# mLSTM stage: rows of running maxima spread by broadcast loads, first head's preparation moved under the projection, last head's gating moved into the attention

## The edit

- The row of minus the running maximum of each head and direction comes by a load from DRAM that writes it to all 128 partitions: into `E` itself for head 0, into `nb` for the others. The selecting matrix, its input and its products on TensorE are gone, and so is the PSUM that they took.
- The columns (`colsA`, `colsB`) are written from PSUM to their place by ScalarE, without the way through DRAM; the decays are taken from where the projection left them.
- After tile (11, 0), and before the projection's last one, (11, 1), head 0 gets its decays, masks, exponentials, key transposes and weighted keys. The values are loaded once the decays have been spread on TensorE. The memory map is laid out anew for it (not shown), since these tiles must not lie on what the projection still reads. One staging tile order changes with it.
- The loads of the queries and of the other tiles still wait for TensorE's end of the projection. The zeroing of the first state waits for the store of the last projection tile, on VectorE, as before.
- The transposes of the last head are made on TensorE after the attention's second scores; VectorE gates that head after its second maximum, and its wait for the last store comes at step 7. GpSimd issues the first attention loads once TensorE has finished the outputs, no longer waiting for ScalarE and VectorE.

```diff
--- before.py
+++ after.py
@@ -273,9 +273,6 @@
             step(prep)
             step(prep)
             step(rest)
-    yield
-    for _ in norm_heads(M_HEADS - 1):
-        pass
 
 
...
@@ -283,8 +280,8 @@
 P1_ORDER = [("v", 2 * (b - 4) + half) for b, half in V_ORDER] + [("qk", i) for i in range(8)]
 P2_ORDER = [("qk", 0), ("qk", 1), ("qk", 2), ("qk", 3), ("v", 5), ("qk", 4)]
 P1B_ORDER = [("tile", 12, 0), ("tile", 6, 0), ("tile", 6, 1), ("gates", 0, 0), ("tile", 7, 0), ("tile", 7, 1), ("tile", 8, 0),
-             ("tile", 8, 1), ("tile", 9, 0), ("rows", 0, 0), ("tile", 9, 1), ("cols", 0, 0), ("tile", 10, 0), ("cols", 1, 0),
-             ("tile", 10, 1), ("tile", 11, 0), ("tile", 11, 1)]
+             ("tile", 8, 1), ("tile", 9, 0), ("rows", 0, 0), ("tile", 9, 1), ("tile", 10, 0),
+             ("tile", 10, 1), ("masks", 0, 0), ("tile", 11, 0), ("tile", 11, 1)]
 
 
...
@@ -1113,40 +1113,46 @@
                         gemm(key, mm_, KT, whi, wlo, hi, lo, staged, key, width=256 if b < 12 else P, block_end=end)
                     step(pending)
                     step(rows)
+                    if b == 11 and mm_ == 0:
+                        while rows:
+                            step(rows)
+                        ml_early()
                 if b == 6:
                     while pending:
                         step(pending)
                     here("PE", "proj1b")
                     rows.append(rows_turn(m))
-            while rows:
-                step(rows)
             here("PE", "mlstm")
+
+        def ml_keys(pr):
+            m = t.ml
+            p = ps.take(e, ("ml k", pr), ml_act, "k", pr)
+            e.wait_ge(*ml_qk[2 + pr].at(2 + pr))
+            for c in range(ST):
+                mm = e.transpose(p.full[:, c * P:(c + 1) * P], m.qk[2 + pr][:, c * P:(c + 1) * P], ident)
+            mm.then_inc(*ml_pe.mark("k", pr))
+
+        def ml_early():
+
+            ml_keys(0)
+            p = ps.take(e, ("ml dec",), ml_dve, "dec")
+            e.wait_ge(*ml_const.at("tabs"))
+            e.wait_ge(*ml_dve.at("decays"))
+            mm = e.matmul(p.full[:, 0:ROWS * ST], t.ml.mats[0:ROWS, 0:P], t.proj1.dex[:].rearrange("p a b -> p (a b)"),
+                          start=True, stop=True)
+            mm.then_inc(*ml_pe.mark("dec"))
 
         def ml_prepare(h):
             m = t.ml
             i, pr, lo = h % 2, h // 2, 64 * (h % 2)
             part = slice(lo, lo + 64)
             qt, kt = m.qk[pr], m.qk[2 + pr]
+            if h == 2:
+                ml_keys(1)
             if h % 2 == 0:
-                p = ps.take(e, ("ml k", pr), ml_act, "k", pr)
-                e.wait_ge(*ml_qk[2 + pr].at(2 + pr))
-                for c in range(ST):
-                    mm = e.transpose(p.full[:, c * P:(c + 1) * P], kt[:, c * P:(c + 1) * P], ident)
-                mm.then_inc(*ml_pe.mark("k", pr))
                 yield
             for dr in range(2):
-                p = ps.take(e, ("ml M", h, dr), ml_dve, "E", h, dr)
-                e.wait_ge(*ml_const.at("tabs"))
-                hd = dr * 4 + h
-                for hf in range(2):
-                    mm = e.matmul(p.half[hf], m.sel[:, hd * P:(hd + 1) * P], m.nm[:, hf * HALF:(hf + 1) * HALF],
-                                  start=True, stop=True)
-                mm.then_inc(*ml_pe.mark("M", h, dr))
                 yield
-            if h == 0:
-                p = ps.take(e, ("ml dec",), ml_dve, "dec")
-                mm = e.matmul(p.full[:, 0:ROWS * ST], m.mats[0:ROWS, 0:P], m.dex[:], start=True, stop=True)
-                mm.then_inc(*ml_pe.mark("dec"))
             for j0 in (0, 4):
                 for dr in range(2):
...
@@ -1255,9 +1262,12 @@
                 if u < n:
                     scores(u)
                 if u == 1:
+                    for _ in early:
+                        pass
                     p_t = ps.take(e, (name, "t"), num_lo, name, n - 1, 1)
                 if u == 3:
-                    p_o = ps.take(e, (name, "o"), res_done, name, n // 4 - 1)
+                    emptied = (name, "o"), res_done, name, n // 4 - 1
+                    p_o = ps.take_at(e, ps.place["ml o", M_HEADS - 1], *emptied) if early else ps.take(e, *emptied)
                 if 1 <= u < n + 1:
                     turn_over(u - 1)
                 if u >= 3:
@@ -1455,10 +1465,10 @@
 
         ffn(1)
         proj1()
-        for _ in ml_order(ml_prepare, ml_outputs, ml_norm):
-            here("PE", "ml early")
+        ml_order(ml_prepare, ml_outputs, ml_norm)
+        here("PE", "ml early")
         here("PE", "attn1")
-        attention("attn1", "mix1", lambda h: h, t.mix1.at, True)
+        attention("attn1", "mix1", lambda h: h, t.mix1.at, True, ml_norm(M_HEADS - 1))
         out_proj(t.mix1, "mix1", "attn1", ("out1",), 4, [4, 5, 6, 0, 1, 2, 3, 7], "mix")
         ffn(2)
...
@@ -1670,8 +1680,8 @@
             yield
             for n in range(2):
                 e.wait_ge(*ml_pe.at("rows", n))
-                out = st.room(e)
-                e.activation(out, ps.of[("rows", n)].full, ACT.Identity).then_inc(*staged.mark("rows", n))
+                e.activation((t.ml.colsA, t.ml.colsB)[n][:].rearrange("p a b -> p (a b)"), ps.of[("rows", n)].full,
+                             ACT.Identity).then_inc(*staged.mark("rows", n))
                 yield
 
...
@@ -1711,29 +1721,39 @@
                     e.activation(out, ps.of[key].full, ACT.Sigmoid if b in (10, 11) else ACT.Identity,
                                  scale=M_QK ** -0.5 if b == 9 else 1.0,
                                  bias=vc("gate_bias") if b == 12 else 0.0).then_inc(*staged.mark(key))
+                    if b == 11 and m_ == 0:
+                        while rows:
+                            step(rows)
+                        for dr in range(2):
+                            ml_decay(0, dr)
+                        ml_keys(0)
                 if b == 6:
                     while pending:
                         step(pending)
                     rope_drained(m)
                     rows.append(rows_work(m, st))
-            while rows:
-                step(rows)
             fence("mlstm")
             for j in range(st.n - 2, st.n):
                 e.wait_ge(*st_stored[j % 2].at("p1b", j))
-            e.wait_ge(*rows_stored.at("all"))
+
+        def ml_keys(pr):
+            e.wait_ge(*ml_pe.at("k", pr))
+            e.activation(t.ml.ktok[:, :, pr * P:(pr + 1) * P], ps.of[("ml k", pr)].full.rearrange("p (c k) -> p c k", c=ST),
+                         ACT.Identity).then_inc(*ml_act.mark("k", pr))
+
+        def ml_decay(h, dr):
+            E = t.ml.E[h % 2][dr]
+            e.wait_ge(*ml_masked.at(h, dr))
+            e.activation(E[:], E[:], ACT.Exp).then_inc(*ml_act.mark("E", h, dr))
 
         def ml_prepare(h):
-            m = t.ml
-            i, pr = h % 2, h // 2
             if h % 2 == 0:
-                e.wait_ge(*ml_pe.at("k", pr))
-                e.activation(m.ktok[:, :, pr * P:(pr + 1) * P], ps.of[("ml k", pr)].full.rearrange("p (c k) -> p c k", c=ST),
-                             ACT.Identity).then_inc(*ml_act.mark("k", pr))
+                if h:
+                    ml_keys(h // 2)
                 yield
             for dr in range(2):
-                e.wait_ge(*ml_masked.at(h, dr))
-                e.activation(m.E[i][dr][:], m.E[i][dr][:], ACT.Exp).then_inc(*ml_act.mark("E", h, dr))
+                if h:
+                    ml_decay(h, dr)
                 yield
             for _ in range(5):
...
@@ -2373,16 +2399,46 @@
                         e.wait_ge(*hi_stored[j % 2].at(m.name, j))
                         e.wait_ge(*lo_stored[j % 2].at(m.name, j))
                     rows.append(rows_work(m))
-            while rows:
-                step(rows)
             fence("mlstm")
-            for j in range(13, 15):
+            for j in range(11, 13):
                 e.wait_ge(*st_stored[j % 2].at("p1b", j))
-            e.wait_ge(*rows_stored.at("all"))
+            e.memset(t.ml.C[:, :, 0, :], 0.0).then_inc(*ml_dve.mark("zero C"))
+
+        def ml_decay(h, dr):
+
+            m, row, E = t.ml, 32 * dr + h, t.ml.E[h % 2][dr]
+            if h == 0:
+                e.wait_ge(*minus_M_in[dr].at(0))
+                e.wait_ge(*staged.at("rows", 0))
+            else:
+                e.wait_ge(*minus_M_in[2 + dr].at(h))
+            if h >= 2:
+                e.wait_ge(*ml_pe.at("l", h - 2, dr, 4))
+            e.tensor_tensor(E[:], (m.nb[dr] if h else E)[:], m.colsA[:, :, row:row + 1].to_broadcast([P, ST, P]),
+                            ALU.add).then_inc(*ml_dve.mark("E", h, dr))
+
+        def ml_weighted(h):
             m = t.ml
+            e.wait_ge(*ml_act.at("k", h // 2))
+            for dr in range(2):
+                row = 32 * dr + h
+                if h:
+                    e.wait_ge(*ml_pe.at("kv", h - 1, 4, dr))
+                e.tensor_tensor(m.kw[dr][:], m.ktok[:, :, h * 64:(h + 1) * 64],
```

(142 more changed lines are left out.)

40 lines of the change are left out of this document (15 added, 25 removed).

## What the kernel has to compute

```python
def mlstm_scan(q, k, v, log_i, log_f):
    ...
    def step(carry, inp):
        C, n, m = carry
        q_c, k_c, v_c, li, lf = inp
        b = jnp.cumsum(lf, axis=-1)
        a_inter = b + m[..., None]
        d = jnp.where(tril, b[..., :, None] - b[..., None, :] + li[..., None, :], NEG_INF)
        m_t = jnp.maximum(a_inter, jnp.max(d, axis=-1))
        w_inter = jnp.exp(a_inter - m_t)
        s = jnp.exp(d - m_t[..., None]) * jnp.einsum('bhtd,bhsd->bhts', q_c, k_c)
        num = (w_inter[..., None] * jnp.einsum('bhvd,bhtd->bhtv', C, q_c)
               + jnp.einsum('bhts,bhsv->bhtv', s, v_c))
        den = w_inter * jnp.einsum('bhd,bhtd->bht', n, q_c) + jnp.sum(s, axis=-1)
        h = num / jnp.maximum(jnp.abs(den), jnp.exp(-m_t))[..., None]
        ...
        decay = jnp.exp(b_end + m - m_new)
        wg = jnp.exp(g - m_new[..., None])
        C_new = decay[..., None, None] * C + jnp.einsum('bhs,bhsv,bhsd->bhvd', wg, v_c, k_c)
...
    hm = bidirectional_mlstm(...)
    hm = rms_norm(hm.transpose(0, 2, 1, 3), g_mh.reshape(M_HEADS, M_V_DIM))
    hm = (hm * jax.nn.sigmoid(mo.reshape(B, S, M_HEADS, M_V_DIM))).reshape(B, S, M_HEADS * M_V_DIM)
    ...
    ha = dilated_attention(qa, ka, heads(av, A_HEADS))
    ...
    return jnp.concatenate([hm, ha], axis=-1).astype(h.dtype) @ w_out
```

## The kernel as it stood

| | |
|---|---|
| time, median of 3 runs | 3489.07 us (3488.34 to 3489.13) |
| profiled execution, its own time | 3495.66 us |
| its span | 3493.9 us |
| TensorE busy | 3294.1 us (94%) |
| VectorE busy | 2086.9 us (60%) |
| ScalarE busy | 1300.4 us (37%) |
| GpSimd busy | 401.6 us (11%) |

### Profiler output for the unedited kernel

One profiled execution on the slowest core, in us unless ns is written; L12 is line 12 of the kernel. 1 busy time (PEld: TensorE's weight loads), 2 busy tenths in 40 slices (PEclk: granted clock), 3 DMA queues, 4 the chain that ended last, 5 costly groups with the idle time before them and its releaser, 6 DMA issues. The chain is left out here.

```text
span 3493.9 us, 39565 instructions
## 1 busy us (share of the span) xinstructions
PE 3294.1 (94%) x16038; PEld 2695.6 (77%) x16038; DVE 2086.9 (60%) x2663; ACT 1300.4 (37%) x1874; POOL 401.6 (11%) x508
## 2 busy tenths in 40 slices
PE   6999999999998779999999999889989999998998
PEld 3788888878786668878888888767878787786887
DVE  7555555554843879755565555653259886325886
ACT  4222222232331148533222222452137754224772
POOL 0000000021011112110100001001001200100120
PEclk8999999999998779999999999989999999999999
DMA  4222222226344068511322222214434212444321
GB/s 195 89 93 73 91 79 85 87 71 110 127 164 168 25 89 92 95 49 62 108 85 85 85 85 85 70 59 143 116 73 67 58 37 86 133 115 77 63 58 61
DMA packets 136965, 313.46 MB, mean 90 GB/s; under 512 B 55144, under 2 KB 72332, under 8 KB 125776
## 3 DMA queue, kind: packets, MB, share of 16 engines
q1 hardware_dynamic: 74240, 210.80, 19.1%
q0 software_dynamic: 62544, 100.14, 13.4%
HBM read 258.71 MB, written 52.19 MB: 89 GB/s over the span
## 5 line engine op out<-in xcount | busy, mean ns | idle before, releaser
L2040 DVE TENSOR_TENSOR w_lo<-w_raw,w_hi 128x1024 fp32r<-128x1024 f32 (+1 forms) x131 | 219.2, 1673 | 339.0 <-ACT w_hi L1478 339.0
L833 PE MATMUL psum<-a_hi,w_hi 128*128 128x512 f32 x704 | 276.7, 393 | 5.2 <-DVE a_lo L2162 3.8
L833 PE MATMUL psum<-a_lo,w_hi 128*128 128x512 f32 x704 | 275.4, 391 | 0.0
L833 PE MATMUL psum<-a_hi,w_lo 128*128 128x512 f32 x704 | 275.3, 391 | 0.0
L1234 PEld LDWEIGHTS psum<-mats,attn_num 128*128 128x128 f32 x1536 | 169.3, 144 | 121.8 <-ACT attn_num L1802 92.0
L2534 DVE TENSOR_TENSOR attn_tl<-psum,attn_th 128x512 fp32r<-128x512 f32 x384 | 247.4, 683 | 21.7 <-ACT attn_th L1793 18.4
L1234 PE MATMUL psum<-mats,attn_num 128*128 128x128 f32 x1536 | 215.1, 284 | 45.1 <-ACT attn_num L1802 34.9
L1793 ACT ACTIVATE attn_th<-psum 128x512 fp32r<-128x512 f32 x384 | 209.8, 597 | 126.5 <-PE psum L1234 117.4
L2230 DVE SCALAR_TENSOR_TENSOR x<-psum,cols,x 128x1024 f32<-128x1024 f32 x144 | 184.3, 1282 | 94.1 <-PE psum L833 94.0
L1478 ACT ACTIVATE w_hi<-w_raw 128x1024 fp32r<-128x1024 f32 (+1 forms) x131 | 183.8, 1403 | 142.4 <-PE psum L833 39.6
L2528 DVE TENSOR_REDUCE attn_sm<-psum 128x1 f32<-128x1024 f32 x128 | 155.8, 1219 | 30.2 <-PE psum L1224 30.0
(11 more groups left out here) (569 smaller groups left out, 8455.0 us busy)
## 6 DMA issues: line engine op xcount, KB each, us to landing
w_raw<-in_w_ada SPq DMA_DIRECT2D x52, 1024.0 KB, 4.9
w_raw<-in_w_gu SPq DMA_DIRECT2D x44, 1024.0 KB, 5.0
w_raw<-in_w_in SPq DMA_DIRECT2D x34, 1024.0 KB, 5.0
w_raw<-in_w_down SPq DMA_DIRECT2D x22, 1024.0 KB, 4.9
w_raw<-in_w_out SPq DMA_DIRECT2D x12, 1024.0 KB, 8.9
qk_hi_scratch<-p_out_hi POOLq DMA_DIRECT2D x18, 512.0 KB, 3.0
qk_lo_scratch<-p_out_lo POOLq DMA_DIRECT2D x18, 512.0 KB, 3.8
w_early<-in_w_ada SPq DMA_DIRECT2D x8, 1024.0 KB, 18.1
```

The source lines that it names most:

```text
L833: mm = e.matmul(bank, a[:, k * width + m * P:k * width + (m + 1) * P], b(k, h), start=(ends[0] and k == order[0] and i == 0), stop=(ends[1 ...
L2040: e.tensor_tensor(like(src, lo), src, like(src, hi.bitcast(F32)), ALU.subtract).then_inc(*w_done.mark(n, part))
```

## Measured

Change in run time: -0.24%.

The changed kernel takes 3480.45 us (median of 14 runs, 3476.55 to 3483.83) against 3488.70 us (median of 14 runs) for the kernel before: ratio 0.9976, interval 0.9967 to 0.9984. It is faster, by 8.3 us instead of the 29 us forecast, and outside the range of 3450 to 3472 us. In two later sessions, on two chips, the changed kernel took 3480.75 and 3479.31 us against 3493.19 and 3495.78 us: ratios 0.9960 (0.9946 to 0.9974) and 0.9955 (0.9941 to 0.9969).

What follows compares the result with a forecast made beforehand. TensorE was taken to bound the whole program, but loads and a four-engine chain the stretch where the change acts. Savings of 21, 5 and 3 us sum to 29 us, giving 3460 us, range 3450 to 3472.

Steps and rivals of the forecast that it cites:

- the head of the mLSTM: Last projection matmul to first mLSTM output product: most preparation moves under the last projection tile, saving 21 us.
- run of heads: Heads 1 to 3 of the mLSTM: spreading matmuls vanish, a third of some 15 us counted, saving 5 us.
- the store wait: Start of the mLSTM: zeroing of the first state still waits for the last projection tile's store, until 1101.5 before.
- quieter queues: Start of the mLSTM: store and values, issued into less busy queues, should have landed by about 1095 to 1098.
- the 10.3 us counted for it: Start of the mLSTM: chain from first state product to first output, 10.3 us before, stays after the projection.
- the forecast's own mark: Start of the mLSTM: the first output product comes near 1105 instead of 1126.9, 21 us saved.
- The end of the mLSTM: Start of the attention: bound by scores, moving about 1.5 us; first maximum 3.6 us sooner, 3 us net.
- The case for slower: Last projection tiles: TensorE waits for keys, decays or PSUM, row loads delay heads; some 35 us, 3495 us; chance 0.03.

## Looking back

### Why the prediction was wrong

The forecast was 29 us: 21 at the head of the mLSTM (the work moved under the last projection tile), 5 in its run of heads (the spreading products taken from TensorE), 3 at its end (the last head's gating moved into the attention). The times show 8.3 us in the first comparison, and 12.4 and 16.5 us in two later ones. The traces show 16.2 us between the last two projection tiles and the attention: 12.6 us net from an earlier start of the mLSTM, 3.7 us from the overlapped end, and nothing from the run of heads. The earlier start and the overlapped end are where the gain comes from.

The main cause of the shortfall inside the mLSTM is one wait that the change left in place: VectorE zeroes the first state only once the last projection tile has been stored, 11.8 us after the last projection matmul. With that wait moved to the first write that needs it, the kernel took 3474.2 us instead of 3480.75, and the mLSTM was a further 8.2 us shorter. The intervals of these two times overlap, so the size rests on the traces, which agree within 0.8 us between executions of one kernel.

**The head of the mLSTM, 21 us forecast, 12.6 found: the step that failed.** The prediction named the store wait and assumed that the store would land 3 to 6 us after the projection, in quieter queues. The memset came 11.8 us after the last projection matmul, later than the 9.8 us of the kernel before. The chain behind the wait was shorter than the 10.3 us counted for it: 7.1 us from the memset to the first output product (1106.58 to 1113.66), as the state products were already made. So by the forecast's own mark, the first output product, which was to come 13 us after the last projection matmul, it came after 18.9 us, and after 9.5 us with the wait moved. Without the wait the head would have given its 21 us: the first product of decays and scores then began 23.9 us sooner than in the kernel before, 22.1 us after the 1.8 us below are taken off. Two things made the store late. First, the queues were not quieter: they moved 280 GB/s in the 13 us from 1092 us, against 282 before, and 316 GB/s in the 13 us from 1095 us, when the changed kernel's projection ends. The loads of queries, rows and mask all start at that point. The store landed 8.5 us after its issue, against 7.6 us in the kernel before (8.5 to 8.9 against 7.1 to 8.1 us in three traces of each). That these loads are what slows it fits the rows but was not tested by itself. Second, the exponentials of the first head had gone ahead of the last tile's sigmoid on ScalarE, so that a table load stood between the last matmul and the copy out of PSUM:

```profile
1083.66 1.28 ACT L1747 ACT_TABLE_LOAD   x1
1084.95 2.01 ACT L1747 ACTIVATE ml_E<-ml_E 128x1024 f32<-128x1024 f32 x2
...
1095.26 1.28 ACT L1721 ACT_TABLE_LOAD   x1 [7.39 <-PE psum L833]
```

The copy began 1.8 us after the last matmul instead of 0.5. The Trainium skill, page "ScalarE: Activation LUTs", section "What ACT_TABLE_LOAD costs", gives about 1283 ns for the load and adds about 1380 ns of drain for every switch. The trace agrees with the load (1.28 us), but the copy starts 1.29 us after the load does, so here the switch costs only the load.

**The work moved under the last tile is not free.** Key transposes and the spreading of decays take 1.0 and 0.75 us of a TensorE that is busy without a gap there: the last two projection tiles last 23.4 us instead of 21.7. The sum had left these 1.8 us out.

**The run of heads, 5 us forecast, nothing found: a step that failed.** It was counted that a third of the 15 us of spreading products for heads 1 to 3 lies on the path. From the first product of decays and scores to the last sum the stretch takes 111.2 to 111.6 us, before 110.8 to 111.5. TensorE is busy 17.3 us less there. VectorE, busy 88.4 of 111.3 us before and 90.2 of 111.6 after, exchanges its waits: for inter-chunk products of TensorE 9.0 us before and 4.3 after (7.7 to 9.4 and 3.9 to 4.3 over three traces of each), for ScalarE's squares 5.2 before and 8.5 after (4.0 to 5.2 and 8.5). From the list of waits of the changed kernel (engine, line waited for: us in total, times, longest):

```profile
DVE ml_ss L2513 <- ACT sq L1777: 8.5, 3, 4.9
DVE ml_num L2486 <- PE psum L1194: 4.3, 3, 2.5
```

The weightings of keys for heads 1 to 3 take it 8.2 us instead of 6.0 (7.1 in a second trace of the kernel before), as the first of them for head 1 now meets a mask on GpSimd. With the rows of heads 1 to 3 spread by TensorE again, the stretch took 115.3 us, 3.5 us of that behind the first head alone. There the eight product records of head 1 took 7.0 us at a granted clock of 0.50, where the kernel before made the same ones at the same point in 3.6 us at 0.99. So the term failed because in the kernel before the products lay beside the path of VectorE, ScalarE and GpSimd: taking them away shortened none of the distances from head to head. The loads keep head 1 clear of what its products cost at the lower clock that the early start finds there, and buy nothing measurable for heads 2 and 3.

**The end of the mLSTM, 3 us forecast, 3.7 found: right, with some luck in its parts.** The reason given was right: the first maximum is now bound by the scores, whose loads stand behind the third head's store. But the scores were to move about 1.5 us against that store and moved 0.6 us (11.0 us behind its issue instead of 11.6); the rest, 3.1 us, is that the first maximum follows the first score after 2.3 us instead of 5.4, more than the forecast had left for it. With the old end put back the kernel took 3.0 us more, and the distance from the last sum to the first maximum was again 19.1 us instead of 15.0 to 15.5.

**The case for slower did not arise.** The forecast's own danger was that TensorE, inside its last projection tiles, would wait for the moved work. It runs from the projection tile into the transposes, the decays and the next tile without a gap, and the row loads held up no head.

**From 16.2 us in the mLSTM to 8.3 in the first comparison.** The forecast took all the rest of the program as unchanged. From the first of the last two projection tiles to the first maximum of the attention, three traces of either kernel agree within 0.8 us. Behind it, where all but the attention's first steps is code that the change does not touch, they took 2237.2 to 2244.3 us in the kernel before and 2232.3 to 2242.6 us in the changed one. The traces with long remainders have TensorE longer at the lower of its two levels there (102 us against 85 us in two traces of the changed kernel whose remainders differ by 10.3 us). Neither of the two traced executions of the first comparison is a typical one: the kernel before was traced in 3495.7 us, above all 14 of its times, the changed kernel in 3476.6 us, the lowest of its 14. So the traces cannot say where its other 8 us went. The difference between sessions lies mostly in the median of the kernel before, 3488.7, 3493.2 and 3495.8 us, while the changed one stayed at 3479.3 to 3480.8. That this spread is by chance, and not a part of the gain given back in the second transformer block, is not shown: only a few executions were traced.

### What to carry to other kernels

When work is pulled ahead of a meeting point, list every wait that stays behind it and ask which will end last then: here one wait for a store, which the old order had hidden and only a later write needed, kept some 6.5 us of the gain by the times and 8.2 us by the traces. Count also what the moved work displaces: its own time on the bound engine (1.8 us here), and the activation table that the next function needs again (1.3 us on the path). An engine's removed work is worth only what the others wait for it: 17.3 us less of TensorE in a run of heads that VectorE, ScalarE and GpSimd pace made it no shorter. And the same product can lie beside the path at one granted clock and in it at another: the same eight records took 3.6 us at 0.99 and 7.0 us at 0.50, the latter after TensorE had waited 10.8 us.

### What was not expected of the hardware

A VectorE weighting of 128x512 from two SBUF inputs, 0.68 us alone, took up to 2.86 us where it met GpSimd's addition of the mask (2.33 us at its shortest). Every stretched one began while a mask was running and ended 0.5 to 0.6 us after it. One of 3.93 us, in the kernel whose state was zeroed without the store wait, began inside one mask (1106.68 to 1109.04) and ended at 1111.89, only after the next (1108.99 to 1111.33). With the order changed so that the two no longer meet, all eight weightings took 0.68 to 0.69 us. The Trainium skill, page "SBUF — State Buffer", section "SBUF: two separate sides", says that VectorE and GpSimd share a port pair as an exclusive lock, held for a whole instruction by whichever starts first, when the VectorE operation has two SBUF inputs and the GpSimd operation reads SBUF. The weightings, which end just behind the mask, agree with it. Some masks became longer in the changed kernel too, 2.54 us in the median and 3.25 at most against 2.34 and 2.72 before; they stayed as long (3.26 us at most) where no weighting met them, so something else stretches them. The rows point to the decays: each mask of 3.24 to 3.26 us began during a decay that reads both inputs from SBUF (a mask at 1115.87, its decay from 1115.70 to 1116.92). Masks that began during a decay with one input in PSUM, as in the kernel before (1127.23, decay from 1127.08 to 1128.29), took 2.34 to 2.35 us. With the rows of heads 1 to 3 spread by TensorE again, so that only head 0's decays read both inputs from SBUF, only head 0 had a mask of 3.24 us.

A store of 512 KB landed in a median of 3.4 us over the projection and in 8.5 us when issued with the mLSTM's loads (7.6 us in the kernel before), although those go through another queue.
